# Fourteen residual buffers, a split start of the last stage, and a reordered opening in an eight-core encoder block

### What is the reference?

```python
h = rmsnorm(x, g_mix)
p = h @ w_in                                    # (B, S, 9216)
# A: causal conv4, then RG-LRU (recurrence over time), gated by gelu, @ lru_w_out
# B: (sc_b * causal_conv3(sc_c * sc_v)) @ sc_w_out
merged = sigmoid(gate_lru) * y_lru + sigmoid(gate_sc) * y_sc
x = x + merged @ w_o
h = rmsnorm(x, g_ffn)
u = causal_dwconv(h @ ffn_w_up, ffn_conv_w)     # width 3, (B, S, 2 * 5632)
x = x + (silu(u_gate) * u_val) @ ffn_w_down
out = rmsnorm(x, g_final)
```

### What does the change do?

There are four edits. The residual pieces `xs` get 14 buffers in place of 8, the six new ones where the finished recurrence kept `hs`; SyncE issues the load of piece n once piece n-14 has been added, where it was n-8. In the last stage TensorE computes the tenth group's half of the first six outputs before it waits for the eleventh group's gated tiles. In the opening, the first slab is issued only when the twelfth of the 16 `xm` pieces is there, and the two gate matrices go behind the second slab and four `xT` loads; ScalarE reads three short-conv pieces after the first `xt` tile, where it was the fourth. In the first four units ScalarE scales one half-slab of LRU weights per unit, where it was two, one, one, none.

```diff
+NXS = 14
-        xs = [at("xs%d" % i, [128, GW], F32, o + i * 1376) for i in range(8)]
+        xs = [at("xs%d" % i, [128, GW], F32, o + (i * 1376 if i < 8 else O_SC + (i - 8) * 1376)) for i in range(NXS)]
...
+            pe.wait_ge(gated_done, FG * (NGRP - 1))
+            pe.wait_ge(dn_added, 16 * (NGRP - 2))
+            def fin_part(tb, m, group):
+                for cl in range(FG):
+                    last = pe.matmul(ps[:, (KC * tb + m) % 6, 0:TBW],
+                                     lhsT=wd[2 * group + cl // 2][:, cl % 2, m * 128:(m + 1) * 128],
+                                     rhs=gated[(NGRP - 2 + group) % 2][:, cl, tb * TBW:(tb + 1) * TBW],
+                                     start=(group == 0 and cl == 0), stop=(group == 1 and cl == FG - 1))
+                return last
+            for m in range(6):
+                pe.wait_ge(acc_out, 8 * NGRP - (1 if m < 3 else 0))
+                fin_part(0, m, 0)
             pe.wait_ge(gated_done, FG * NGRP)
-            pe.wait_ge(acc_out, 8 * NGRP)
-            pe.wait_ge(dn_added, 16 * (NGRP - 2))
             for tb in range(TB):
                 for m in range(KC):
                     n = KC * tb + m
                     if n >= 6:
                         pe.wait_ge(fin_added, n - 5)
-                    for cl in range(2 * FG):
...
+                        fin_part(tb, m, 0)
+                    last = fin_part(tb, m, 1)
                     last.then_inc(result, 1)
...
             sc_acc(0)
-            for t in range(4):
-                tile_squares(t)
+            tile_squares(0)
             for p in PRE[0][4:7]:
                 read_piece(p)
-            for t in range(4, 8):
+            for t in range(1, 8):
                 tile_squares(t)
...
-                if i == 0:
-                    scale_weights(4)
-                    scale_weights(5)
-                elif i <= 2:
-                    scale_weights(5 + i)
+                if i < 4:
+                    scale_weights(4 + i)
...
-            pool.dma_start(out=gwa[:, :, :].rearrange("p k n -> p (k n)"), in_=gwa_d[:, :]).then_inc(gw_in, 16)
-            pool.dma_start(out=gwx[:, :, :].rearrange("p k n -> p (k n)"), in_=gwx_d[:, :]).then_inc(gw_in, 16)
+            pool.wait_ge(xm_in[11], 16)
             load_slab(0)
-
             pool.wait_ge(xm_in[KC - 1], 16)
             load_slab(1)
             for m in range(4):
                 load_xT(m)
+            pool.dma_start(out=gwa[:, :, :].rearrange("p k n -> p (k n)"), in_=gwa_d[:, :]).then_inc(gw_in, 16)
+            pool.dma_start(out=gwx[:, :, :].rearrange("p k n -> p (k n)"), in_=gwx_d[:, :]).then_inc(gw_in, 16)
...
-                if n >= 8:
-                    sp.wait_ge(wo_added, n - 7)
-                    sp.wait_ge(xs_in[n % 8], 16 * (n // 8))
-                sp.dma_start(out=xs[n % 8][:, :], in_=xmT_d[:, m, 2 + g * GW:2 + (g + 1) * GW]).then_inc(xs_in[n % 8], 16)
+                if n >= NXS:
+                    sp.wait_ge(wo_added, n - NXS + 1)
+                    sp.wait_ge(xs_in[n % NXS], 16 * (n // NXS))
+                sp.dma_start(out=xs[n % NXS][:, :], in_=xmT_d[:, m, 2 + g * GW:2 + (g + 1) * GW]).then_inc(xs_in[n % NXS], 16)
```

More of the change, by code:

```diff
@@ L295, in build_program @@
         xt_in = sem("xt_in")
-        xs_in = [sem("xs_in%d" % i) for i in range(8)]
+        xs_in = [sem("xs_in%d" % i) for i in range(NXS)]
         wox_in = [sem("wox_in%d" % i) for i in range(2)]
@@ L1120, in vector_program @@
                     dve.wait_ge(result, RESULT_NO[("wo", g, m)])
-                    dve.wait_ge(xs_in[n % 8], 16 * (n // 8 + 1))
-                    dve.tensor_tensor(out=xr[:, m, g * GW:(g + 1) * GW], in0=ps[:, n % 6, 0:GW], in1=xs[n % 8][:, :],
+                    dve.wait_ge(xs_in[n % NXS], 16 * (n // NXS + 1))
+                    dve.tensor_tensor(out=xr[:, m, g * GW:(g + 1) * GW], in0=ps[:, n % 6, 0:GW], in1=xs[n % NXS][:, :],
                                       op=ALU.add).then_inc(wo_added, 1)
```

### Where does the old version spend its time?

The page is one execution under the profiler, slowest core; times in us unless marked ns, Lnnn a source line. Parts: engine busy times, 40 slices in busy tenths (PEclk is TensorE's granted clock), DMA queues, the critical chain, the costliest instruction groups (busy, mean ns, idle before and its releaser), DMA issues.

```text
span 2052.5 us, 30534 instructions; the slowest of 8 cores (2041.8 to 2052.5 us)
## 1 busy us (share of the span) xinstructions
PE 1892.6 (92%) x11732; PEld 1152.1 (56%) x11732; DVE 1059.8 (52%) x1206; ACT 758.2 (37%) x871; POOL 113.8 (6%) x196
## 2 busy tenths in 40 slices
PE   0688899898989999999996999999999999999987
PEld 0444445454545666666664666565565655656666
DVE  3537888888772111112364455536535456355548
ACT  3259878767882111110212332131221312313233
POOL 0000000000000000000000000000000000000025
PEclk9989999999999999999998999999999999999998
DMA  8975754325443454334664434344353542543404
GB/s 246 211 225 160 156 130 120 62 42 95 73 80 69 71 93 79 67 62 81 140 117 89 73 72 83 52 93 83 62 86 71 92 69 56 103 74 71 83 1 165
DMA packets 41710, 197.84 MB, mean 96 GB/s; under 512 B 3936, under 2 KB 18528, under 8 KB 20832
## 3 DMA queue, kind: packets, MB, share of 16 engines
q0 software_dynamic: 19008, 136.85, 38.1%
q1 hardware_dynamic: 22560, 59.05, 8.8%
HBM read 324.33 MB, written 8.39 MB: 162 GB/s over the span
## 4 chain that ended last, share of the span: by engine, by line
PE 71%; DVE 12%; ACT 6%; DMA 5%; issue 4%; SPq 1%; DVEq 0%; ACTq 0%; POOLq 0%
PE ps L593 29%; PE ps L370 16%; PE ps L613 12%; PE ps L546 4%; DVE xc L981 3%; DMA xt<-xw 3%; PE ps L440 2%; PE ps L644 2%; PE ps L408 2%; DVE rr L1059 2%; DMA xs<-xmT 2%; DVE ii L1052 1%; DMA xm<-xmT 1%; DVE ab L961 1%; SPq L1285 1%
## 5 line engine op out<-in xcount | busy, mean ns | idle before, releaser
L593 PE MATMUL ps<-h2T,slab 128*128 128x342 bf16 x4128 | 600.6, 307 | 0.0
L593 PEld LDWEIGHTS ps<-h2T,slab 128*128 128x128 bf16 x4128 | 399.9, 97 | 200.5 <-issue 2.9
L408 PE MATMUL ps<-hT,slab 128*128 128x342 bf16 (+1 forms) x1456 | 233.7, 316 | 28.3 <-ACT sb_c L701 17.7
L613 PE MATMUL ps<-gated,slab 128*128 128x512 bf16 x1152 | 250.1, 379 | 0.0
L370 PE MATMUL ps<-hT,slab 128*128 128x342 bf16 x1536 | 230.5, 308 | 0.0
L1177 DVE TENSOR_TENSOR xr<-ps,xr 128x1024 f32<-128x1024 f32 x144 | 172.3, 1222 | 98.1 <-PE ps L613 98.1
L1144 DVE SCALAR_TENSOR_TENSOR acv<-upv,par_s,acv 128x1024 f32<-128x1024 f32 x88 | 112.8, 1282 | 196.1 <-ACT acv L868 196.1
L408 PEld LDWEIGHTS ps<-hT,slab 128*128 128x128 bf16 x1456 | 144.7, 100 | 116.1 <-issue 34.0
L370 PEld LDWEIGHTS ps<-hT,slab 128*128 128x128 bf16 x1536 | 149.5, 97 | 75.8
L613 PEld LDWEIGHTS ps<-gated,slab 128*128 128x128 bf16 x1152 | 112.7, 98 | 134.6
L440 PE MATMUL ps<-xT,wlx 128*128 128x512 bf16 x768 | 172.7, 383 | 0.5 <-DMA xT<-xpT 0.5
(11 more groups left out here) (134 smaller groups left out, 1840.2 us busy)
## 6 DMA issues: line engine op xcount, KB each, us to landing
slab<-w_up POOLq DMA_DIRECT2D x44, 1024.0 KB, 8.0
slab<-w_inp POOLq DMA_DIRECT2D x36, 1024.0 KB, 9.2
xt<-xw SPq DMA_DIRECT2D x24, 1024.0 KB, 9.2
slab<-w_dn POOLq DMA_DIRECT2D x22, 1024.0 KB, 11.0
xT<-xpT POOLq DMA_DIRECT2D x12, 1024.0 KB, 18.2
xm<-xmT SPq DMA_DIRECT2D x16, 514.0 KB, 23.4
xs<-xmT SPq DMA_DIRECT2D x48, 171.0 KB, 3.4
wst<-w_lx SPq DMA_DIRECT2D x8, 1024.0 KB, 13.2
```

The source lines that it names most:

```text
L408: last = pe.matmul(ps[:, bk, 0:c1 - c0], lhsT=wv[:, k, w0:w0 + 128], rhs=hT[:, k, c0:c1], start=(k == 0), stop=(k == KC - 1))
L593: last = pe.matmul(ps[:, 3 * wi + g, 0:GW], lhsT=wv[:, k, wi * 128:wi * 128 + 128], rhs=h2T[:, g, k, :], start=(k == 0), stop=(k == KC - 1))
L613: last = pe.matmul(ps[:, d0 + nb, :], lhsT=wd[cl // 2][:, cl % 2, m * 128:(m + 1) * 128], rhs=gated[H % 2][:, cl, nb * 512:(nb + 1) * 512] ...
```

### How long did it take before?

| | |
|---|---|
| median time | 2053.4 us (lowest 2051.8) |
| profiled execution, its own time | 2054.0 us |
| its span, slowest core | 2052.5 us (other cores from 2041.8) |
| TensorE busy | 1892.6 us, 92% of the span |
| VectorE, ScalarE, GpSimd busy | 52%, 37%, 6% |
| granted TensorE clock, mean by core | 0.978 to 0.982 |
| shares of the chain that ended last | TensorE 71%, VectorE 12%, ScalarE 6%, DMA 5%, issue 4% |

### What was predicted before the run?

The prediction took TensorE to bound most of the kernel, with the change acting where TensorE waits. Its terms, 14 + 4 + 3 + 1 + 1 = 23 us, taken from 2053.4 us gave 2030 us, between 2015 and 2045.

### Faster or slower?

Run time went down by 0.79%.

| | before | after |
|---|---|---|
| median time | 2054.0 us | 2036.9 us |
| ratio, 95% interval | | 0.9921, 0.9909 to 0.9933 |
| profiled execution / slowest span | 2054.0 / 2052.5 us | 2038.5 / 2037.0 us |
| mean of the eight spans | 2048.2 us | 2030.4 us |
| TensorE busy (share) | 1892.6 us (92%) | 1906.2 us (94%) |

The kernel became 0.8% faster, 16 us by the ratio (0.0079 x 2053 us). This program has executions that are some per cent longer with one die at a lower clock: the median before counts one of them (2053.4 us without it), the ratios leave them out, and where too few others remained for an interval, single times are given.

A forecast was written before the change was run, and what follows sets the result against it.

The forecast's parts named there:

- the 8 us for the opening and the scaling: Opening and first four units: 4 us from TensorE's first wait, 3 us from its ScalarE waits, 1 us from weight scaling.
- Residual loads, 14 us: End of the output projection: nearly all of TensorE's 15.4 us wait before the first up projection comes back, 14 us.
- Opening, 4 + 3 us: Opening: 4 us off TensorE's 49.6 us wait for the sum of squares, 3 us off its 17.7 us ScalarE waits.
- weight scaling, 1 us: First unit's chain: one half-slab of scaling, about 4.08 us in one stretch, is left for the fourth unit; gain 1 us.
- Reading order and weight scaling: Opening and first unit: 3 us from TensorE's shorter waits for ScalarE's reads, 1 us from a half-slab left for later.
- Last stage, 1 us: Last stage: 24 products fill the 7.8 us wait for the gated tile, but GpSimd's sum starts little earlier; 1 us.
- The other side: Opening and recurrence: reordered tiles and slabs arrive later, units carry the delay on; 2062 us, slower by over 2% 0.02.

### Why was the prediction right, and where it was off?

The main cause of the measured 16 us is one late transfer. Before the change a residual piece took 33.7 us to land (median of the 48 pieces: 3.4 us), because it was in flight together with the 1 MB up slabs that are issued as the output projection lets its slabs go; TensorE then stood 15.4 us before the up projection. Seven of the 48 residual loads went out behind the first up slab. With fourteen buffers a load is issued six outputs earlier, only the last one goes out behind that slab (it landed in 8.9 to 11.6 us), and TensorE's wait is 0.9 us. Two kernels show it. The buffers alone took 2036.6 us, ratio 0.9922, as much as the whole change (0.9921). The old eight buffers with the up slabs held until the last residual load was issued took 2034.5 us, ratio 0.9913. So the collision cost the time, and either way around it gives it back.

The prediction summed 14 + 4 + 3 + 1 + 1 = 23 us to 2030 us; the time is 2036.9 us, inside its range of 2015 to 2045 us and within the 2% to which it gave 0.87. By the mean of the cores the stages gave 17.8 us (the mean span went from 2048.2 to 2030.4 us). That the sum came so near is in part luck: the 8 us for the opening and the scaling were not there (a loss of 1.2 us instead), and 4 us of that were made up by two terms that were too small. Its terms, by the mean of the cores:

- **Residual loads, 14 us: right, a little low.** The stage became 16.3 us shorter. The wait itself gave 14.5 us on the cores compared; 2 us more came from the products behind it, which ran at the low clock after the idle time. The prediction priced a wait of TensorE without that.
- **Opening, 4 + 3 us, and weight scaling, 1 us: this step failed.** The prediction took part of TensorE's first wait (49.6 us) and of its waits for ScalarE's reads (17.7 us) as time that the first recurrence unit gets back. Both shrank, to 43.2 and 4.5 us in the slowest cores, and the first product came 5.8 us earlier. But the first unit started at 145.0 us where it was 144.3, and kernels with the opening as before start it at 143.1 to 144.3 us: nothing was gained. The load order alone brought the first product 6.8 us forward and the first unit 1.1 us, within that spread. What happened is that another wait took over. Before the change the first unit waited for TensorE's short-conv products: the eighth earlier-window tile had landed at 113.5 us and was squared by 116.2, and the product with the row norms came at 124.2. After it TensorE stood 10.3 us before that product, for the eighth tile, which landed only at 118.7 us, 5.2 us later than before. The 16 transfer engines are full there in both kernels (share 1.00 to 1.03 between 80 and 120 us), and a TensorE that is earlier lets its slabs go earlier: the fourth slab was issued at 91.0 us instead of 108.7 and landed ahead of the tile, not behind it. That the slab delayed the tile is read from the traces and was not tested alone. That the transfers hold the first unit of the changed kernel is shown: with half of the columns of the eight tiles loaded, 4 MB less, the tile landed 8.1 us and the unit started 10.4 us earlier. The profile of before had the busy transfer engines in sight: its DMA line stands at 8, 9 and 7 tenths in the first three of 40 slices, against 47% over the span.
- **Reading order and weight scaling.** TensorE waits 4.5 us in all for ScalarE's reads where it waited 17.7, and that bought nothing, as the eighth tile was still to come. What the reading order alone gives, with the loads as before, was not tried. The 4.08 us that the prediction read for a half-slab of scaling are ten scalings; a half-slab is eight, 3.3 us. The three kernels with one half-slab of scaling per unit took 474.2 to 475.3 us for the units, the five with the old rhythm 473.1 to 473.7 us; about 1 us lost is likely, but scaling and reading order were not parted, and the clock differs by core too.
- **Last stage, 1 us: right in kind, too small.** With only this part changed the ratio was 0.9984 (0.9973 to 0.9996), some 3 us. 24 products ran inside the wait for the last gated tile, which fell from 7.8 to 3.7 + 1.1 us. The prediction held GpSimd's sums to be a fixed end; in fact they follow the outputs: TensorE's last wait for them stayed at 3.7 us and came forward.
- **The other side,** tiles that reach the recurrence later and units that carry the delay on, came true in its first half: the eighth tile landed 5.2 us later. It cost little, because the unit had waited for TensorE's products even longer: 0.7 us at the first unit and 0.5 us in the units by the mean of the cores, hardly more than kernels with the same opening differ.

By parts: 16 us from the buffers, 3 us from the last stage, the opening between nothing and a loss of some 3 us (16 + 3 - 16 measured; the intervals are about 3 us wide each way).

The Trainium skill, DMA: Bandwidth & Descriptors, section Issuing engines are not separate DMA queues, says that transfers issued by different engines run on the same 16 DMA engines and interleave. This case agrees: the residual loads came from SyncE and the up slabs from GpSimd, and holding back the up slabs cut VectorE's wait for residual loads from 16.8 us to nothing in the last third of the output projection.

### What carries over to other kernels?

When a small load lands ten times later than its median, look at what big loads were issued beside it: more lead for the small one, or a later start for the big ones, are both cheap, and here each gave some 16 us. In a stretch where the DMA share is near 1.0, order the loads by what the *end* of the stretch needs and count bytes; shortening the first wait of an engine there was worth nothing by itself. Ask also what an earlier engine lets go: its freed buffer can send a large load ahead of the one that the stretch ends on. Work that depends only on finished data belongs in the wait for the last operand, and it paid in full here, where the engines behind it follow the outputs.

### What did the runs show of the hardware?

An idle TensorE was paid for twice. Three windows of the kernel before around the wait that ended at 1100.36 us (us, length, busy time of the engines, granted clock, share of the transfer engines, GB/s):

```profile
1085.00:1100.00 15.00, 0.00 (x0) 0.00 (x0) 5.86 (x14) 1.47 (x3) 0.00 (x0) 0.59 0.68 143
1100.00:1105.00 5.00, 4.64 (x19) 2.65 (x20) 1.01 (x3) 0.49 (x1) 0.00 (x0) 0.54 0.01 3
1105.00:1110.00 5.00, 5.00 (x35) 3.36 (x35) 2.25 (x7) 0.26 (x1) 0.00 (x0) 1.00 0.00 0
```

TensorE did nothing for 15.4 us, and the granted clock of the next 5 us was 0.54, mostly the 1.2 GHz level; then it was 1.00, which is 2.4 GHz. The same 16 products took 4.56 us instead of 2.51. The Trainium skill, TensorE: Matmul & The Clock Gate, section Part 1: The HAM clock gate, has two levels, with the lower one after idle time; the trace agrees with 0.54 and 1.00.

The clock in the recurrence differs by core. In the changed kernel it was 0.97 on one core from 140 to 240 us and 0.79 to 0.81 on another, both means between the two levels, and the units took 471.5 and 478.0 us there; a third core at 0.97 took 475.0 us, so the clock is not all of it. A difference of a few us in the units is therefore not read from one core; the mean of the eight is steadier.
